# Three gate products of the own block computed in the opening of the mixers stage instead of the projection stage

### Which function is being tuned?

```python
p = (h @ w_in).astype(jnp.float32)
aq, ak, av, az, abeta, aa, bq, bk, bv, bg, blr = jnp.split(p, points, axis=-1)
...
def gated_head_norm(o, w, z, n_heads):
    on = o * lax.rsqrt(jnp.mean(o * o, axis=-1, keepdims=True) + EPS) * w.astype(jnp.float32)
    return from_heads(on * jax.nn.silu(to_heads(z, n_heads)))
...
mix_x = jnp.concatenate([gated_head_norm(gdn_x, gdn_norm, sx['a_z'], A_HEADS),
                         gated_head_norm(gla_x, gla_norm, sx['b_g'], B_HEADS)], axis=-1)
```

### Which lines change?

Only `Z0` stays in the projection. `Z1`, `G0` and `G1` become `late(0)`, `late(1)`, `late(2)` in the mixers' lists, the first in two halves, so there are four pieces. Queries stay in SBUF (in the half of `h_lo` that the other blocks used), the gates in that of `h_hi`. The `silu` of the gates is taken near the end of the mixers. Within the projection, `BQT`'s eviction and the split of the last gate weights change places with the query norms. An allocator with holes (`Arena`) lets tiles of the mixers take over the weights' space after the late products, so the zeroing of some tiles moves behind the first of them, onto GpSimd, and the loads of chunk 1 behind the last. `dynamic_dma_scratch_size=1024` is added where the program is set up.

```diff
-JOBS_OWN = [..., "Q0", "Q1", "BQT", "Z0", "Z1", "G0", "G1"]
+JOBS_OWN = [..., "Q0", "Q1", "BQT", "Z0"]
+JOBS_LATE = [("Z", 1), ("G", 0), ("G", 1)]
...
 # projection, sync
-            sp.wait_ge(qk_done, norm_no(OWN, "Q1"))
-            sp.wait_ge(act_evac, evac_no(OWN, "BQT"))
-            sp.dma_start(ext_v[:, :, 0:D], ext_t).then_inc(ext_out, 16)
-            sp.wait_ge(act_evac, evac_no(OWN, "G0"))
-            sp.dma_start(ext_v[:, 0, D:EXT], ext_tok[:, 0, :]).then_inc(gates_out, 16)
...
 # projection, tensor
                     job(b, "BQT")
-                    job(b, "Z0")
                     l2_sums(b, "Q0")
-                    l2_sums(b, "Q1")
-                    for j in ("Z1", "G0", "G1"):
-                        job(b, j)
+                    job(b, "Z0", between=lambda: l2_sums(OWN, "Q1"))
 # projection, scalar
-            split_w(7)
-            by_channel(OWN, "BQT", E_BQ, 0.125)
             ln_exp()
             norm(OWN, "Q0")
+            by_channel(OWN, "BQT", E_BQ, 0.125)
             norm(OWN, "Q1")
-            for o, kinds in ((0, "Z"), (512, "G")):
-                for i in range(TB):
-                    gated(f"{kinds}{i}", ext_tok[:, i, o:o + 512])
+            split_w(7)
+            to_rec(OWN, "Z0", z[:, 0, 0:512])
 # projection, vector
-            rest_w(7)
             for j in ("Q0", "Q1"):
                 normalized(OWN, j, ext_t[:, :, E_Q:E_Q + 512], P ** -0.5)
+            rest_w(7)
 # mixers, sync
-            sp.wait_ge(gates_out, 48)
             sp.dma_start(picks[:, :], t["sel"]).then_inc(picks_in, 16)
             both(load_prep, 2)
             both(load, 0)
             both(load_prep, 3)
-            both(load, 1)
             both(load_prep, 4)
             both(load_prep, 5)
             both(load_prep, 6)
+            sp.wait_ge(late_full, len(JOBS_LATE))
+            both(load, 1)
             early.load_tab(sp, t, C_W, NTAB, tab_w_in)
-            for i in range(TB):
-                sp.dma_start(ext_in[i][:, :], ext[i, :, 0:D]).then_inc(ext_in_done, 16)
...
 # mixers, tensor
+            def late(n, ks):
+
+                kind, i = JOBS_LATE[n]
+                w_lo, w_hi = [x["ZG".index(kind)][1] for x in (own.w_lo, own.w_hi)]
+                wait(pe, late_out, n - 1)
+                for k in ks:
+                    for j, (h, w) in enumerate(((h_hi, w_hi), (h_hi, w_lo), (h_lo, w_hi))):
+                        mm = pe.matmul(IV[n % 2][:, :], h[:, k, i * P:(i + 1) * P], w[:, k, :],
+                                       start=k == 0 and j == 0, stop=k == KD - 1 and j == 2)
+                if ks[-1] == KD - 1:
+                    mm.then_inc(late_full, 1)
...
             both(gate_rows, 3)
+            late(0, range(0, 4))
             gates(0, 4)
             key_products(0, 4)
             gates(1, 4)
             key_products(1, 4)
+            late(0, range(4, KD))
             update_b(1, 3)
             update_b(0, 3)
             both(gate_rows, 4)
+            late(1, range(KD))
             key_products(1, 5)
             gates(1, 5)
             gates(0, 5)
...
             update_b(0, 4)
+            late(2, range(KD))
             both(gates, 6)
 # mixers, scalar
+            def late(n):
+
+                kind, i = JOBS_LATE[n]
+                o = 512 * "ZG".index(kind)
+                act.wait_ge(late_full, n + 1)
+                copy(z[:, i, o:o + 512], IV[n % 2][:, :]).then_inc(late_out, 1)
+
+            def gated(i):
+                act.wait_ge(late_out, len(JOBS_LATE))
+                act.activation(z[:, i, :], z[:, i, :], ACT.Silu).then_inc(z_done, 1)
...
             both(decays, 3)
+            late(0)
             exponentials(1, 4)
             exponentials(0, 4)
             decays(1, 4)
             decays(0, 4)
+            late(1)
             exponentials(1, 5)
             exponentials(0, 5)
             decays(1, 5)
             decays(0, 5)
+            late(2)
             spread(1, 0)
...
             both(copy_b, 9)
+            for i in range(TB):
+                gated(i)
             both(decay_q, 10)
             both(copy_b, 10)
 # mixers, vector
             def zero_states():
-                dve.wait_ge(gates_out, 48)
-                for s in (*run_a, back_a, saved_fwd, *state_b):
+                for s in state_b:
                     ins = dve.memset(s[:, :, :], 0.0)
 # mixers, gpsimd
-            for x in (*invT[0], *invT[1], *low32, *low64, *corner32, *corner64):
+            for x in (invT[0][0], invT[1][0]):
                 pool.memset(x[:, :, :], 0.0)
...
+            def zero_rest():
+
+                pool.wait_ge(late_full, 1)
+                for d in dirs:
+                    pool.wait_ge(packed[d], GROUPS[1][-1])
+                for x in (*low32, *low64, *corner32, *corner64, invT[0][1], invT[1][1], back_a, *run_a, saved_fwd):
+                    ins = pool.memset(x[:, :, :], 0.0)
+                ins.then_inc(zero_late, 1)
+                pool.wait_ge(zero_late, 1)
...
             for n in GROUPS[1]:
+                if n == GROUPS[1][-1]:
+                    zero_rest()
                 both(pack, n)
```

More of the change, by code:

```diff
@@ L17 @@
 import itertools
-import itertools
-from contextlib import ExitStack
+import math
+from contextlib import ExitStack, contextmanager
 import numpy as np
@@ L74 @@
 REC = R_V + 512
-E_Q, E_BQ, E_BK, E_Z, E_BG = 0, 512, 768, 1024, 1536
-EXT = 2048
+E_Q, E_BQ, E_BK = 0, 512, 768
 SEL_DIR, SEL_TURN = 0, SLOTS
@@ L136, in semaphores, with __init__, take, pair @@
     return sem, clear
-def overlay(nc, sb, name, shape, dtype=F32):
-    offset = (nc.sbuf_base + 31) // 32 * 32
-    return sb(name, shape), nc.alloc_sbuf_tensor_at(f"{name}_r", shape, F32R, offset=offset)
+class Arena:
+    def __init__(self, nc):
+        self.nc, self.holes, self.held = nc, [((nc.sbuf_base + 31) // 32 * 32, nc.sbuf_usable_end)], {}
+    def take(self, name, shape, dtype=F32):
+        size = (math.prod(shape[1:]) * (1 if dtype == I8 else 4) + 31) // 32 * 32
+        at, end = next(h for h in self.holes if h[1] - h[0] >= size)
+        self.holes[self.holes.index((at, end))] = (at + size, end)
+        self.held[name] = (at, at + size)
+        return self.nc.alloc_sbuf_tensor_at(name, shape, dtype, offset=at)
+    def pair(self, name, shape):
+        raw = self.take(name, shape)
+        return raw, self.nc.alloc_sbuf_tensor_at(f"{name}_r", shape, F32R, offset=self.held[name][0])
+    def give(self, *names):
+        for name in names:
+            self.holes.append(self.held.pop(name))
+        merged = []
+        for a, b in sorted(h for h in self.holes if h[1] > h[0]):
+            if merged and merged[-1][1] == a:
+                merged[-1] = (merged[-1][0], b)
+            else:
+                merged.append((a, b))
+        self.holes = merged
+    @contextmanager
+    def stage(self):
+        mine = []
+        def take(name, shape, dtype=F32):
+            mine.append(name)
+            return self.take(name, shape, dtype)
+        def pair(name, shape):
+            mine.append(name)
+            return self.pair(name, shape)
+        yield take, pair
+        self.give(*mine)
 def rows(ap, n):
@@ L231, in load_prep, with stage_project @@
         sp.dma_start(x[:, PBV:PREP], rec[c, :, R_BV:R_BV + 512]).then_inc(s, 16)
-def stage_project(nc, t, rec, ext, col, silu_c, sel, mod_sums, unit, first, early, gates_out):
+def stage_project(nc, t, rec, arena, col, silu_c, sel, mod_sums, unit, first, own, early):
     with ExitStack() as ctx:
-        sb = lambda name, shape, dt=F32: ctx.enter_context(nc.sbuf_tensor(name, shape, dt))
+        sb, pair = ctx.enter_context(arena.stage())
         bank = lambda name: ctx.enter_context(nc.psum_tensor(name, [P, 512], F32))
@@ L241, in stage_project @@
         ident, ones = tab[:, 0, :], tab[:, 1, :]
[L243 to L246, removed]
+        w_raw, w_lo = zip(first[0], own.w_lo[0], pair("w_lo2", [P, KD, GROUP_COLS[2]]), own.w_lo[1])
+        hi_space, w_hi = zip(first[1], own.w_hi[0], pair("w_hi2", [P, KD, GROUP_COLS[2]]), own.w_hi[1])
+        h_raw, h_lo = own.h_lo
+        h_hi = own.h_hi[1]
         recb = sb("recb", [P, TB, REC])
@@ L466, in turn, with job @@
                 mm.then_inc(turn_full, 1)
-            def job(b, j):
+            def job(b, j, between=None):
                 i = JOB_SEQ.index((b, j))
@@ L487, in job @@
                     for k in range(KD):
+                        if between and k == KD // 2:
+                            between()
                         terms = (hi, w_hi[g]), (hi, w_lo[g]), (lo, w_hi[g])
@@ L658, in to_rec @@
                 act.activation(dst, acc(b, j)[:, 0:512], ACT.Copy).then_inc(act_evac, 1)
-            def gated(j, dst):
-                act.wait_ge(job_full, full(OWN, j))
-                act.activation(dst, acc(OWN, j)[:, 0:512], ACT.Silu).then_inc(act_evac, 1)
             def by_channel(b, j, o, scale):
@@ L1080, in group_of, with stage_mixers @@
```

(137 more changed lines are left out.)

35 lines of the change are left out of this document (12 added, 23 removed).

### What does the profiler show before the change?

The page is one execution under the profiler, slowest core; times in us unless marked ns, Lnnn a source line. Parts: engine busy times, 40 slices in busy tenths (PEclk is TensorE's granted clock), DMA queues, the critical chain, the costliest instruction groups (busy, mean ns, idle before and its releaser), DMA issues. The chain is left out here.

```text
span 1111.7 us, 18810 instructions; the slowest of 8 cores (1099.8 to 1111.7 us)
## 1 busy us (share of the span) xinstructions
PE 1009.2 (91%) x7140; PEld 884.2 (80%) x7140; DVE 652.1 (59%) x1358; ACT 504.7 (45%) x1094; POOL 291.9 (26%) x381
## 2 busy tenths in 40 slices
PE   5798999999999999998995798978798979999996
PEld 1396989898898989988785687967687549999995
DVE  0586464655657576544278777784657465455554
ACT  0545152434425245244363688867631344443442
POOL 0161414051431415201121480878522000000000
PEclk9898888888999999999997899989899889999998
DMA  9923435435352543636473463312133804455430
GB/s 284 317 86 78 147 78 160 117 113 159 89 190 62 185 129 119 219 114 221 145 231 112 157 192 96 116 58 58 57 127 103 316 5 152 171 196 201 171 133 38
DMA packets 56810, 158.57 MB, mean 143 GB/s; under 512 B 6769, under 2 KB 34193, under 8 KB 48914
## 3 DMA queue, kind: packets, MB, share of 16 engines
q1 hardware_dynamic: 56722, 157.38, 43.5%
HBM read 126.01 MB, written 31.34 MB: 142 GB/s over the span
## 5 line engine op out<-in xcount | busy, mean ns | idle before, releaser
L483 PE MATMUL acc<-h_hi,first_r 128*128 128x256 f32 x640 | 124.6, 295 | 5.6 <-DVE h_lo_r L777 5.6
L490 PE MATMUL acc<-w_hi_r,h_hi 128*128 128x512 f32 (+1 forms) x320 | 120.0, 375 | 0.0
L490 PE MATMUL acc<-w_hi_r,h_lo_r 128*128 128x512 f32 (+1 forms) x320 | 117.6, 368 | 0.0
L490 PE MATMUL acc<-w_lo_r,h_hi 128*128 128x512 f32 (+1 forms) x320 | 117.6, 367 | 0.0
L646 ACT ACTIVATE ytmp<-ytmp 128x512 f32<-128x512 f32 x38 | 24.0, 632 | 200.1 <-DVE ytmp L855 200.1
L483 PEld LDWEIGHTS acc<-h_hi,first_r 128*128 128x128 f32 x640 | 107.2, 205 | 5.6 <-DVE h_lo_r L777 5.6
L2676 PE MATMUL ga<-h_hi,gu_hi 128*128 128x256 f32 x352 | 100.3, 285 | 4.0 <-DVE h_lo_r L2835 4.0
L2676 PE MATMUL ga<-h_lo_r,gu_hi 128*128 128x256 f32 x352 | 100.3, 285 | 0.0
L2676 PE MATMUL ga<-h_hi,first_r 128*128 128x256 f32 x352 | 100.1, 284 | 0.0
L1004 POOL TENSOR_TENSOR sq<-ytmp 128x512 f32<-128x512 f32 x20 | 21.0, 1051 | 286.7 <-ACT ytmp L646 286.7
L483 PE MATMUL acc<-h_lo_r,first_r 128*128 128x256 f32 x320 | 94.0, 294 | 0.0
(11 more groups left out here) (345 smaller groups left out, 2532.2 us busy)
## 6 DMA issues: line engine op xcount, KB each, us to landing
records<-recb SPq DMA_DIRECT2D x9, 2832.0 KB, 15.5
first<-w_gate_up SPq DMA_DIRECT2D x22, 1024.0 KB, 6.0
mod_w<-w_mod_rest SPq DMA_DIRECT2D x128, 128.0 KB, 2.2
rin<-records SPq DMA_DIRECT2D x22, 512.0 KB, 4.1
wd<-w_down SPq DMA_DIRECT2D x22, 512.0 KB, 3.8
w_lo<-w_piece SPq DMA_DIRECT2D x4, 2048.0 KB, 14.4
xt<-x_chain_t SPq DMA_DIRECT2D x7, 1024.0 KB, 7.8
first<-records SPq DMA_DIRECT2D x22, 256.0 KB, 4.1
```

The source lines that it names most:

```text
L483: mm = pe.matmul(a[:, c * BT:(c + 1) * BT], w[:, k, at], h[:, k, :], start=k == 0 and n == 0, stop=k == KD - 1 and n == 2)
L490: mm = pe.matmul(a[:, 0:GROUP_COLS[g]], h[:, k, tok], w[:, k, :], start=k == 0 and n == 0, stop=k == KD - 1 and n == 2)
```

### How long did it take before?

| what | before |
|---|---|
| device time, median of 3 runs | 1124.74 us |
| the runs | 1124.74, 1115.15, 1130.38 us |
| span of the profiled execution, slowest core | 1111.7 us |
| spans of the 8 cores | 1099.8 to 1111.7 us |
| TensorE (PE) busy | 1009.2 us, 91% |
| VectorE (DVE) busy | 652.1 us, 59% |
| ScalarE (ACT) busy | 504.7 us, 45% |
| GpSimd (POOL) busy | 291.9 us, 26% |

### What was expected?

TensorE was taken to set the pace up to 550 us, with waits for VectorE and loads behind; 10 - 2 - 1 = 7 us saved, 8 if the clock holds, brings 1124.7 to about 1116.5 us, range 1103 to 1128.

### What happened to the run time?

New time over old: 0.9878, so faster.

The changed kernel takes 1107.57 us (median of 20 runs, lowest 1099.79), the kernel before on the same chips 1118.32 us (20 runs, lowest 1114.06). The ratio is 0.9878, with a 95% interval from 0.9842 to 0.9913: 13.6 us less, 9.7 to 17.7 by the interval. In part of the runs of both kernels (up to 1208 us before, 1190 after) the cores of one die ran longer at a lower granted clock, down to about 0.80; such runs are in the two medians, but not in the ratio.

What follows compares the result with a forecast made beforehand.

Steps and rivals of the forecast that it cites:

- The end of the projection: Projection's end: three products, 16.3 us of TensorE, leave; the split of the last gate weights then ends it, some 10 us earlier.
- The opening: Opening of the mixers: moved pieces of 2.7, 2.7, 5.4 and 5.4 us fall near three TensorE waits, 14.9 us together.
- what doesn't fit: Opening of the mixers: the part of the moved products that the waits don't take in, charged 2 us.
- the clock might hold: Opening of the mixers: TensorE, kept busy, may hold its full clock through the waits; raises the gain from 7 to 8 us.
- The strongest way to the other side: Opening: late products at half clock, 10.9 us each, delay what VectorE needs; 20 us longer, about 1135 us; no separate chance.
- The activation of the gates: End of the mixers, where ScalarE often waits: four tiles of 0.60 us and two table loads move there, charged 1 us.
- The round trip was hidden: Queries and gates through memory: the trip was hidden, so dropping it removes only its waits; no size given.

### Why the prediction held, and where a term of it missed

I forecast 8 us less, from 10 saved at the end of the projection, 2 lost in the opening, 1 lost at the end of the mixers, and a little for the clock. Measured were 13.6 us less (9.7 to 17.7): ratio 0.9878. The main cause is that three gate products left a stretch where TensorE set the pace for one where it waits. (End of the projection: from the load of the mixers' table to the start of the mixers; opening: from there to their first state product; both as medians over the cores.) The projection's end became 11.0 us shorter (30.7 to 19.7 us), and the opening of the mixers, which took the products in, became 4.1 us shorter as well (83.1 to 79.0 us), since TensorE kept its full clock. Set beside the forecast in absolute times (1116.5 us, measured 1107.57), 6.4 us of the 8.9 us between them are the base: 1124.74 us as the median of three runs, 1118.32 of twenty.

- **The end of the projection: right.** The prediction said that three products of 5.44 us, 16.3 us in all, would leave, that the stage would then end with the split of the last gate weights, and that some 10 us would be saved; it is 11.0. The split's remainder ended at 538.66 us, where 540.8 was forecast on a core that was about 2 us later. With the split put back ahead of the query norms, as it stood before, the stretch took 15.4 us instead of 19.7 and the ratio to the kernel before was 0.9807. That kernel ran on a slower chip, where a kernel with the projection as before took 32.5 us for this stretch instead of 30.7, so the 16.3 us come out as 15.3 or as 17.1, by the chip that one compares with.
- **The opening: the step that missed.** "I charge 2 us for what doesn't fit" has the wrong sign: it measured 4.1 us of gain. The prediction had seen that the clock might hold, and gave it 1 us. With only 2 of the 24 matmuls of each late product left, the opening took 83.3 us, 4.3 more than with the full work. With useless matmuls of about the pieces' lengths in the same places, the unchanged kernel's opening took 80.1 us, on a slower chip, and the kernel ran at 0.9977 (0.9958 to 0.9996) of the time of the kernel before on that chip. Before, each wait of 4 to 6 us lowered the granted clock, and the next products ran at the lower of its two levels (1.2 instead of 2.4 GHz): eight key products took 2.05 us behind a wait and 1.13 us in the changed kernel. VectorE, which leads this stretch, needs what stands behind them: from their start to the gate sums that VectorE waits for, 6.93 us passed before and 4.60 us after, and its wait shrank from 2.78 us (at 612.66 us) to 0.41 (at 597.26). That is 2.3 of the 3.3 us by which the opening of this core became shorter. The Trainium skill (TensorE: Matmul & The Clock Gate, "What's actually happening") says that the throttled state is the clock's default and that activity releases it; the trace agrees, with 0.78 granted where TensorE was busy for 18.81 of 30 us and 1.00 where it was busy for 27.46.
- **The strongest way to the other side.** The prediction named products that run in the way of VectorE, an opening 20 us longer and about 1135 us. With all three at the head of the mixers' lists the opening was 19.6 us longer and the ratio 1.0033. It wasn't the likely case because the pieces stand behind the products that VectorE needs next.
- **The activation of the gates: charged 1 us, nothing seen.** In the changed kernel ScalarE loads the table at 822.80 us, takes 2.00 us for both tiles and then still waits 7.14 us for TensorE. The rest of the mixers took 228.7 us after 227.5, but the cores' ranges overlap (224.3 to 228.1, 226.8 to 230.0), and kernels with the same activation took 227.4 and 227.6.
- **"The round trip was hidden": true of the kernel before, but incomplete.** It was hidden by the very products that leave. With these cut to 2 of 24 matmuls in place and the writes kept, the end of the projection took 21.3 us, and its queries were written only from 534.81 us; without the writes and the `silu` there, and with the same early split, it took 15.4 us (on the slower chip). So 9.4 us could be had with the writes, and about 6 us more only without them. Which part of the 6 us is the writes' and which the `silu`'s isn't shown.
- **Not forecast:** the feed-forward grew from 248.0 to 249.5 us, with the same instructions and, on core 1, nearly the same granted clock (0.95 and 0.94). Off the slower chip, the three kernels with the new allocator show medians of 249.5 or 249.6, the three without it 248.0; one core of the changed kernel took 248.02, but its granted clock was higher just there (0.93 in a window of 10 us where the others had 0.80). The new addresses may be the reason; it wasn't tested and stays open.

### What carries over to other kernels?

Work that a late stage needs and an engine-bound stage computes is worth moving into the waits of the engine downstream, and the place counts for more than the amount: the same products were worth 1.2% in the waits and nothing at the head. Before you price the move, ask what else ended the old stage (here a weight split worth 4.3 us, and a write that the moved work had hidden), and read the granted clock beside each wait: filling waits of 4 to 6 us can pay by itself (2.6 us by the ratio here), as long as the work fits in them. Piece lengths should come from a row of the very same matmul form, as a filler sized by guess came out twice as long.

### What did the runs show of the hardware?

- Removing work can lengthen a stretch. Opening with the late products: 79.0 us, at a granted clock of 1.00 in all but its first 30 us; without them: 83.3 us, at 0.72 to 0.79 in the same part. In the unchanged kernel 17 us of useless matmuls shortened it to 80.1 us, and even 29.3 us of them cost only 1.8 us.
- The granted clock can fall below 1.00 where TensorE is busy without a gap. On the chip of the last two kernels (split put back, waits filled) it stood at 0.81 to 0.93 in many windows of 10 us with 10.00 us of TensorE work, where the first chips had 1.00. The feed-forward's time goes with it: 248.0 us at 0.95 over the stage (kernel before, core 1), 252.8 at 0.92 (waits filled, core 0), 259.2 at 0.89 and 266.1 at 0.85 (split put back, cores 1 and 6). Two cores of a first chip show the same: 266 us at 0.85 (products cut in place).
- A load of ScalarE's table took 1.28 us and the activation behind it started 1.29 us after the load's start (822.80 and 824.09 us), with 0.02 us between the last eviction's end and the load.
